# Forgetting-attention scores in two rounded passes with stacked halves, values of both heads together, and finer waits on the tensor engine

## The edit

Queries and keys of a forgetting pair are scaled once into `q32` and `k32`, rounded by ScalarE, and their low parts taken by VectorE. A head's scores become two rounded matmuls a block: `qhh` (high queries twice) against `khl` (high and low keys stacked), and `qlc` (low queries, and -8 in the other half) against `kgh` (high keys, and the gate sum as high and low part). Blocks are at least 256 columns wide, and the mask is added once a block. The first pair's two panels trade places in the stream with the last two retention-gate panels. Both heads' values follow head 1's transposes, and the score wait names the head. Several waits and the order of a few steps in the hybrid layers change too.

```diff
 KF = F // P
 RH, RDK = 4, 128
 FH, FDH = 8, 64
-FF_W = FDH + FH
+FF_LOW = 32
+FF_W = FDH + FF_LOW + FH
 FF_COLS = KD * FF_W + P - FF_W
+GATE_ROWS = (0, FF_LOW, FDH, FDH + FF_LOW)
 MH, M_NOPE, M_ROPE, M_V, QR, KVR = 4, 64, 32, 64, 256, 128
...
+        FOX_AT = ((3, 256), (3, 0), (2, 0), (4, 0))
+        HALVES = (slice(0, FDH), slice(FDH, P))
+        VALUES_AT = ((2, 0), (5, 2 * P))
...
             def retention(l, idx):
-                def head(h, first):
+                def head(h, first, last_head=False):
                     it = l * RH + h
                     at = idx.fours(h)
                     if first:
+                        pe.wait_ge(*rg.at(l * RH + RH - 2, "T"))
+                    col_panel(bank[0][:], at)
+                    if first:
                         pe.wait_ge(*rg.at(l * RH + RH - 1, "T"))
-                    col_panel(bank[0][:], at)
-                    if not first:
+                    else:
                         ret_turn(it - 1)
...
                 head(0, True)
-                with pe.Fori(1, RH) as h:
+                with pe.Fori(1, RH - 1) as h:
                     head(h, False)
+                head(RH - 1, False, True)
             def fox_scores(it, e):
+                pe.wait_ge(*fx_p.at(it, ("KA", "KB")[e]))
+                pe.wait_ge(*fx_r.at(it, ("GA", "GB")[e]))
                 for qt in range(TT):
-                    b, c = HEAD_AT[qt]
+                    b, c = FOX_AT[qt]
                     n = (qt + 1) * P
-                    pe.matmul(bank[b][:, c:c + n], fq[:, e, qt * P:n], fk[:, e, 0:n], start=True, stop=False)
-                    last = pe.matmul(bank[b][:, c + n - P:c + n], ident16[:], causal, start=False, stop=True)
+                    cols = max(n, 2 * P)
+                    pe.matmul(bank[b][:, c:c + cols], qhh[:, e, qt * P:n], khl[:, e, 0:cols], start=True, stop=False)
+                    pe.matmul(bank[b][:, c:c + cols], qlc[:, e, qt * P:n], kgh[:, e, 0:cols], start=False, stop=False)
+                    for masked in ((0,), (), (), (1, 2, 3))[qt]:
+                        b, c = FOX_AT[masked]
+                        c += masked * P
+                        last = pe.matmul(bank[b][:, c:c + P], ident16[:], causal, start=False, stop=True)
                 last.then_inc(fx_s[e].sem, 1)
             def fox_values(it, e, v):
                 for qt in range(TT):
                     for j in range(qt + 1):
                         blk = FIRST_BLOCK[qt] + j
-                        last = pe.matmul(bank[5][:, 2 * P + qt * FDH:2 * P + (qt + 1) * FDH],
-                                         fpt[:, blk * P:(blk + 1) * P], v_fox[:, j, v(e)], start=j == 0, stop=j == qt)
+                        b, c = VALUES_AT[e][0], VALUES_AT[e][1] + qt * FDH
+                        last = pe.matmul(bank[b][:, c:c + FDH], fpt[:, e, blk * P:(blk + 1) * P], v_fox[:, j, v(e)],
+                                         start=j == 0, stop=j == qt)
                 last.then_inc(fx_v[e].sem, 1)
...
+                    if first:
+                        pe.wait_ge(*ret_end.at(l * RH + RH - 1, "G0"))
                     col_panel(bank[0][:], at)
                     if not first:
                         fox_turn(it - 1, 1)
                     pe.wait_ge(*fx_x[0].at(it, "X"))
                     transposes(fp[:, 0, :], fx_t[0].sem)
                     fox_scores(it, 1)
-                    fox_values(it, 0, v)
-                    if not first:
+                    if first:
+                        pe.wait_ge(*ret_end.at(l * RH + RH - 1, "G1"))
+                    else:
                         pe.wait_ge(*fx_l.at(it - 1, "YL"))
                     col_panel(bank[1][:], at + 1)
                     pe.wait_ge(*fx_x[1].at(it, "X"))
-                    pe.wait_ge(*fx_o[0].at(it, "O"))
+                    pe.wait_ge(*fx_c[0].at(it, "E2"))
+                    pe.wait_ge(*fx_o[0].at(it, "E"))
                     transposes(fp[:, 1, :], fx_t[1].sem)
+                    fox_values(it, 0, v)
+                    fox_values(it, 1, v)
                     if not last_pair:
-                        pe.wait_ge(*fx_q.at(it + 1, "KB"))
+                        pe.wait_ge(*fx_o[0].at(it, "O"))
                         fox_scores(it + 1, 0)
-                    fox_values(it, 1, v)
-                pe.wait_ge(*ret.at(l * RH + RH - 1, "G1"))
                 col_panel(bank[0][:], idx)
                 ret_turn(l * RH + RH - 1)
                 col_panel(bank[1][:], idx + 1)
                 pe.wait_ge(*ret_y.at(l * RH + RH - 1, "Y"))
-                pe.wait_ge(*fx_q.at(l * pairs, "KB"))
                 pe.wait_ge(mask_set, 2)
                 fox_scores(l * pairs, 0)
                 pair(0, True, False)
...
-                        gate_in.at(gate0 + 4, "G"), gn.at(m, "C"), sb_act.at(m * BH + BH - 1, "O"))
+                        gate_in.at(gate0 + 4, "G"), gate_in.at(gate0 + 5, "G"), sb_act.at(m * BH + BH - 1, "O"))
...
                     else:
                         pe.wait_ge(*gn.at(m, "SUM"))
-                        pe.wait_ge(*gate_in.at(m * KD + KD - 3, "G"))
+                        pe.wait_ge(*sb_dve.at(m * BH + 2, "T"))
                         for t in range(TT):
-                            last = pe.matmul(bank[7][:, t:t + 1], cgs[:, t * P:(t + 1) * P], ones[:, 0:1],
+                            last = pe.matmul(bank[4][:, t:t + 1], cgs[:, t * P:(t + 1) * P], ones[:, 0:1],
                                              start=True, stop=True)
                         last.then_inc(gn_pe.sem, 1)
+                        fill(m, 12)
                     if h:
                         pe.wait_ge(*sb_act.at(it - 1, "O"))
                     stick_values(m, h)
                                                 y[:, t, c * P:(c + 1) * P], ident)
                     last.then_inc(gn_pe.sem, 1)
-                fill(m, 12)
                 pe.wait_ge(*sb_dve.at(m * BH + BH - 1, "T"))
+                pe.wait_ge(*gn.at(m, "C"))
                 turn(y_swa, 0)
...
-                for t in range(TT):
+                for group in (0,), (1,), (2, 3):
                     for j, k in enumerate(READY):
                         at, c = w0 + KD // 2 + j // 2, slice(j % 2 * S, (j % 2 + 1) * S)
-                        if t == 0 and j % 2 == 0:
+                        if group == (0,) and j % 2 == 0:
                             panel_ready(at)
-                        last = by_token(bank[OUT_BANKS[1][t]][:], t, k, ygh, ygl, at, c, j == 0, j == KD - 1)
+                        for t in group:
+                            last = by_token(bank[OUT_BANKS[1][t]][:], t, k, ygh, ygl, at, c, j == 0, j == KD - 1)
+                            if t < TT - 1 and j == KD - 1:
+                                last.then_inc(out_pe.sem, 1)
                         if t == TT - 1 and j % 2 == 1:
                             last.then_inc(panel_done, 1)
-                        if m < DEPTH - 1 and t >= 2 and j == KD // 2 - 1:
-                            turn_next(t - 2)
-                    if t < TT - 1:
-                        last.then_inc(out_pe.sem, 1)
+                        if m < DEPTH - 1 and t == TT - 1 and j in (1, 5):
+                            turn_next(j // 4)
                 if m == DEPTH - 1:
                     return
                 first, rest = range(KD // 2), range(KD // 2, KD)
-                for t, tiles, turned in ((0, first, 2), (1, first, None), (0, rest, None), (1, rest, 3),
-                                         (2, range(KD), None), (3, range(KD), None)):
+                for t, tiles, turned in ((0, first, None), (1, first, None), (0, rest, None), (1, rest, 2),
+                                         (2, range(KD), 3), (3, range(KD), None)):
                     pe.wait_ge(*next_lo.at(t, "B"))
                     for k in tiles:
...
-                with act.Fori(1, RH) as h:
+                with act.Fori(1, RH - 1) as h:
                     head(h, False)
+                head(RH - 1, False)
+                for shift in range(2):
+                    fox_queries(l * (FH // 2), shift)
+                for e in range(2):
+                    fox_keys(l * (FH // 2), e)
                 ret_out(l * RH + RH - 1, RH - 1)
+            def fox_queries(it, shift):
+                act.wait_ge(*fx_q.at(it, "Q"))
+                for e in range(2):
+                    act.activation(qhh[HALVES[e ^ shift], e, :], q32[HALVES[e], :], ACT.Copy).then_inc(fx_r.sem, 1)
+            def fox_keys(it, e):
+                act.wait_ge(*fx_q.at(it, "K"))
+                for dst in khl, kgh:
+                    act.activation(dst[HALVES[e], e, :], k32[HALVES[e], :], ACT.Copy).then_inc(fx_r.sem, 1)
...
                 act.wait_ge(*fx_t[e].at(it, "T0"))
-                if e:
-                    act.wait_ge(*fx_v[0].at(it, "P"))
-                elif not first:
-                    act.wait_ge(*fx_v[1].at(it - 1, "P"))
```

(199 more changed lines are left out.)

15 lines of the change are left out of this document (7 added, 8 removed).

## What the kernel has to compute

```python
def forgetting_attention(q, k, v, log_f):
    c = jnp.cumsum(log_f, axis=-1)
    scale = d ** -0.5
    def block(i):                       # 128 queries
        logits = jnp.einsum('bhqd,bhkd->bhqk', qb, k).astype(jnp.float32) * scale
        logits = logits + (cb[..., :, None] - c[..., None, :])
        logits = jnp.where(kpos[None, :] <= qpos[:, None], logits, -1e30)
        p = jax.nn.softmax(logits, axis=-1)
        return jnp.einsum('bhqk,bhkd->bhqd', p.astype(v.dtype), v)

def mixing_sublayer(h, ...):
    rq, rk, rv, rg, fq, fk, fv, ff, gate_r, gate_f = split_cols(h @ w_in)
    # retention: 4 heads of 128, rotated queries and keys, then a norm, silu(rg) and w_o_ret
    log_f = jax.nn.log_sigmoid((ff + b_forget).astype(jnp.float32))
    fox = forgetting_attention(to_heads(fq, 8), to_heads(fk, 8), to_heads(fv, 8), log_f)
    merged = sigmoid(gate_r) * y_ret + sigmoid(gate_f) * (from_heads(fox) @ w_o_fox)
    return merged @ w_out
```

## The kernel as it stood

| | |
|---|---|
| time, median of three | 2929.7 us (2928.54 to 2934.29) |
| the profiled execution: its own time, its span | 2927.72 us, 2925.9 us |
| PE (TensorE) busy | 2886.0 us, 99% of the span |
| DVE (VectorE) busy | 1426.3 us, 49% |
| ACT (ScalarE) busy | 987.3 us, 34% |
| granted TensorE clock, mean | 0.994 |
| the chain that ended last | PE 95%, DVE 2%, ACT 2%, issue 1% |
| scores matmuls (`L670`), values matmuls (`L680`) | 128 and 320 records, each in both mixing sublayers |
| TensorE waited at `L871` (stick-breaking values) for ACT | 7.3 us, 4 times |
| TensorE waited at `L504` for DVE's `tk` (start of retention) | 1.6 us, 2 times |

### Its profile

One profiled execution on the slowest core, in us unless ns is written; L12 is line 12 of the kernel. 1 busy time (PEld: TensorE's weight loads), 2 busy tenths in 40 slices (PEclk: granted clock), 3 DMA queues, 4 the chain that ended last, 5 costly groups with the idle time before them and its releaser, 6 DMA issues.

```text
span 2925.9 us, 35738 instructions
## 1 busy us (share of the span) xinstructions
PE 2886.0 (99%) x13370; PEld 2366.1 (81%) x13370; DVE 1426.3 (49%) x2068; ACT 987.3 (34%) x1546; POOL 0.2 (0%) x4
## 2 busy tenths in 40 slices
PE   9999999999999999999999999999999999999998
PEld 7888888778888888888887878888888877787777
DVE  5444345555554425444254655554433654455455
ACT  4223223333332222233223333332322345544354
POOL 0000000000000000000000000000000000000000
PEclk9999999999999999999999999999999999899999
DMA  4232232112232332322332211223232211132112
GB/s 147 98 100 101 86 119 80 65 51 86 87 102 99 100 101 81 107 95 92 108 113 85 80 51 65 94 94 100 94 102 89 96 58 51 37 99 84 48 44 72
DMA packets 69212, 253.11 MB, mean 87 GB/s; under 512 B 7680, under 2 KB 7808, under 8 KB 68864
## 3 DMA queue, kind: packets, MB, share of 16 engines
q1 hardware_dynamic: 67824, 246.45, 25.3%
q10 hardware_dynamic: 1296, 5.37, 0.5%
HBM read 249.69 MB, written 2.10 MB: 86 GB/s over the span
## 4 chain that ended last, share of the span: by engine, by line
PE 95%; DVE 2%; ACT 2%; issue 1%; DMA 0%; SPq 0%; DVEq 0%; ACTq 0%
PE bank L504 26%; PE bank L506 25%; PE bank L505 25%; PE bank L670 1%; PE bank L680 1%; PE bank L617 1%; PE bank L619 1%; PE bank L618 1%; PE bank L1059 1%; PE bank L1061 1%; PE bank L1060 1%; PE bank L860 1%; PE bank L846 1%; PE bank L871 1%; PE bank L737 1%
## 5 line engine op out<-in xcount | busy, mean ns | idle before, releaser
L504 PE MATMUL bank<-xh,wh 128*128 128x512 f32 x2384 | 941.1, 395 | 6.5 <-DVE start_l L2299 2.0
L506 PE MATMUL bank<-xh,wl 128*128 128x512 f32 x2384 | 930.9, 390 | 0.0
L505 PE MATMUL bank<-xl,wh 128*128 128x512 f32 x2384 | 930.6, 390 | 0.0
L1634 DVE TENSOR_TENSOR wl<-raw,wh 128x1024 fp32r<-128x1024 f32 x460 | 561.0, 1221 | 312.2 <-ACT wh L1172 308.8
L1172 ACT ACTIVATE wh<-raw 128x1024 fp32r<-128x1024 f32 x460 | 482.9, 1052 | 400.5 <-PE bank L506 234.6
L504 PEld LDWEIGHTS bank<-xh,wh 128*128 128x128 f32 x2384 | 449.4, 189 | 103.7 <-issue 5.5
L506 PEld LDWEIGHTS bank<-xh,wl 128*128 128x128 f32 x2384 | 449.1, 188 | 94.6
L505 PEld LDWEIGHTS bank<-xl,wh 128*128 128x128 f32 x2384 | 449.4, 188 | 92.8 <-issue 1.7
L504 PE MATMUL bank<-uh,wh 128*128 (+1 forms) x704 | 274.0, 389 | 0.0
L505 PE MATMUL bank<-ul,wh 128*128 (+1 forms) x704 | 273.9, 389 | 0.0
L506 PE MATMUL bank<-uh,wl 128*128 (+1 forms) x704 | 273.9, 389 | 0.0
(11 more groups left out here) (396 smaller groups left out, 2803.0 us busy)
## 6 DMA issues: line engine op xcount, KB each, us to landing
raw<-stream SPq DMA_DIRECT2D x460, 512.0 KB, 3.2
x<-x_t SPq DMA_DIRECT2D x4, 512.0 KB, 7.6
dec<-decay ACTq DMA_DIRECT2D x2, 1024.0 KB, 6.7
out<-x SPq DMA_DIRECT2D x4, 512.0 KB, 2.6
rp<-rope ACTq DMA_DIRECT2D x2, 512.0 KB, 7.8
g_post<-rows ACTq DMA_DIRECT2D x2, 512.0 KB, 3.6
cst<-const SPq DMA_DIRECT2D x1, 708.5 KB, 10.3
ffraw<-ff_w ACTq DMA_DIRECT2D x2, 316.0 KB, 9.7
```

The source lines that it names most:

```text
L504: pe.matmul(o, wh[:, s, c], rhs_h, start=first, stop=False)
L505: pe.matmul(o, wh[:, s, c], rhs_l, start=False, stop=False)
L506: return pe.matmul(o, wl[:, s, c], rhs_h, start=False, stop=last)
L1634: dve.tensor_tensor(wl[:, at.slot, :], raw[:, at.raw, :], wh[:, at.slot, :].bitcast(F32), ALU.subtract).then_inc(split_lo, 1)
```

## A guess before measuring

TensorE, busy for 99% of the span, was taken to bound the kernel. The terms 17 + 6 + 1 + 3.5 - 1 made 26.5 us less, so 2903 us was predicted, range 2894 to 2914.

## On the chip

Change in run time: -1.5%.

The kernel after takes 2891.48 us (median of four, 2889.18 to 2892.89); the kernel before, timed beside it, 2931.99 us (2928.54 to 2939.31). The ratio is 0.9854, with a 95% interval of 0.9838 to 0.9871. That is 1.5% faster, and outside the range of the prediction on the fast side.

The account below looks back on a forecast made before the run.

Parts of the forecast that it names:

- terms for the mixing sublayers: Mixing sublayers: 17 us from scores, 6 from pair waits, 1 from the wait for tk, less 1 for head 1's softmax.
- term for the hybrid layers: Hybrid layers: reordering attacks waits of 4.8 us at L1059 and 7.3 at L871; 3 to 4 us counted, 3.5 summed.
- The other hybrid wait that was counted: Hybrid layers: the 4.8 us wait at L1059, attacked by reordering and expected to return partly elsewhere.
- The saving in the scores: Forgetting heads' scores on TensorE: from 2.55 us to about 1.5 a head, 17 us over 16 heads.
- The waits of the forgetting pairs: Forgetting pairs: first-pair waits of 3.7 us and later key waits of 2.5 us should both vanish, 6 us.
- The tighter softmax: Head 1 of a forgetting pair: only a 5.6 us panel covers its softmax; should just fit, 1 us taken back.
- The strongest way to the other side: Forgetting heads: roundings make TensorE wait 1.8 us more before 16 transposes, costing 29 us, near 2933; slower had chance 0.03.
- The start of retention: Mixing sublayers: the wait for tk was to go mostly, 1 us less.

## Review

### Why the time fell by 40 us and not by 26.5

**The main cause.** The change is two gains of about 20 us each. With the hybrid layers put back as they were, and only the mixing sublayers changed, the kernel took 2911.6 us, against 2931.6 before and 2891.5 with everything. The prediction's terms for the mixing sublayers came to 23 us, which was 3 too many; its term for the hybrid layers was 3.5 us, where 20 came, and this is what carried the time out of the range. In the mixing sublayers TensorE has less work and no waits from the first forgetting scores on (95.6 to 84.8 us, twice); how that splits into work and waits is read from the traces, as no run takes back one of them alone. In the hybrid layers it has the same work, but its short waits in the stick-breaking stage, for ScalarE's exponential ahead of a head's values, are gone, and with them the stretches at a lower granted clock that followed (80.1 and 75.1 us to 67.8 and 67.8). Two of the hybrid edits taken back one at a time, the early exponential and the early column sums, cost 13.4 and 5.1 us of these 20.

**The step that failed.** The prediction counted 3 to 4 us for the hybrid waits: it took 4.8 and 7.3 us of idle time from the list of waits, supposed that such waits partly return elsewhere, and booked nothing for what they bring behind them. The measured gain of these edits is 15 us by the two traces and 20 us by the medians. Two things were wrong with the term:

- The listed idle time is not the cost of a wait. With ScalarE's exponential put back behind its other steps, TensorE again waited 1.38 us ahead of the first head's values, and the stage took 6.6 us more in each layer, since the granted clock, the share of TensorE's full clock that the profile shows, was 0.59 over the next 12.5 us; the kernel took 2904.9 us, 13.4 us more. When 13 useless matmuls filled that wait, the clock stayed at 1.00 and the kernel took 2892.5 us. The fall to the lower of the clock's two levels, 1.2 GHz of 1.2 and 2.4, was therefore caused there by TensorE's standing still, and it was the larger part of the loss. The Trainium skill, in "TensorE: Matmul & The Clock Gate", section "What's actually happening", says that a hardware monitor sets the clock by how busy the engine has recently been; these two runs, the wait empty and the wait filled, agree. A wait does not always bring the fall: behind 1.37 us at the same place in the second layer of the kernel before, the clock stayed at 1.00.
- All the listed idle time of the stick-breaking stage was won, not half of it. Its four waits are 1.38 and 2.26 us in the first layer and 1.37 and 2.26 us in the second, 7.3 us; the two stages gained 19.6 us, so the 12.3 us left over lie behind them, nearly all of it slow running. With the column sums and the gate panel put back in their old order, so that no panel covers the last exponential, its wait of 2.26 us returned and each stage took 5.7 us more in the trace. In the time that was 5.1 us only, less than the 11.3 us of the two stages: the rest of the traced span was 3.9 us shorter, for reasons left open, and the traced execution was the slowest of its four.

The other hybrid wait that was counted, 4.8 us for low weight panels, was not won. All four of its waits lie between the two hybrid layers, at the products that follow the first layer's output projection. After, TensorE waits there twice for the next layer's input, 2.0 us each, and the stretch from the start of the first output projection to the next layer's first column panels takes 73.7 us, 1.5 more than before.

**The saving in the scores** was sized nearly right: two rounded matmuls a block were to take the place of one unrounded one. A head was to fall from 2.55 us to 1.5 and fell to 1.65, and eight heads of a sublayer from 20.7 to 13.1 us: 15 us in all, for 17 expected. The 0.15 us a head that is missing lies in the two blocks of 256 columns, 0.08 us in the first matmul of each: it starts 0.20 us ahead of its partner behind work of another kind, where two such matmuls in a row stand 0.12 us apart. The four passes of the old scores are seen in their rows (0.91 us for 512 columns, 4 times 0.23). "FP8 and Floating Point Precision" of the Trainium skill, section "TensorE Precision Notes", also counts four for true float32.

**The waits of the forgetting pairs** went as forecast: the 3.7 us ahead of the first scores and the 2.5 us ahead of later ones are gone, and so is a wait of 0.7 us ahead of the last values of each sublayer. **The tighter softmax** of head 1, for which 1 us was taken back, cost nothing: in the first pair its exponentials end at 583.7 us and its transposes start at 585.0, and the trace shows no wait ahead of any of the 16 heads' transposes. The strongest way to the other side, a wait of 1.8 us ahead of each of them, did not happen for that reason.

**The start of retention** was forecast 1 us shorter and became longer: a wait of 3.7 us at the first retention scores of each sublayer, where three waits had made 2.1. Putting the old waits back there changed nothing (2891.2 us): three waits of 0.8, 0.8 and 2.5 us replaced one of 3.7. Most of the lengthening is VectorE's extra work on the gate sums, 1.8 us of rounding and subtracting ahead of the first rotated keys. VectorE's timeline after shows it:

```profile
453.69 0.43 DVE L2461 CAST kgh<-cum 104x512 fp32r<-104x512 f32 x1
454.15 1.40 DVE L2465 TENSOR_TENSOR cum<-cum,kgh 8x512 f32<-8x512 f32 x2
```

With these steps narrowed to 8 columns, which leaves the other gate sums unsplit, the wait fell to 2.4 us and the kernel took 2885.4 us. In the full kernel the granted clock behind the wait was 0.51 over 6 us in the first sublayer:

```profile
465.00:471.00 6.00, 5.24 (x11) 3.29 (x12) 2.99 (x4) 1.06 (x1) 0.00 (x0) 0.51 0.54 175
```

The stretch from the forget gates to the first forgetting scores lost its old wait at those scores (4.0 us in two sublayers) and is still 2.0 us longer in all, so 6.0 us were taken back.

**A second giveback** was not foreseen either, and is read from the trace alone, since no run isolates it. The output projection now does the last two token tiles together, so both are finished at the same moment. From the start of TensorE's last matmul to the end of the span it is 7.4 us before and 9.5 us after (and 7.4 us with the hybrid layers put back as they were), because the last tile's scaling and addition stand behind those of the tile before. This is 2.1 of the 3.5 us by which the stretch from the start of this projection to the end grew. The end of the trace before and of the trace after:

```profile
2918.51 0.39 PE L1061 MATMUL bank<-wl,ygh 128*128 128x512 f32 x1
...
2920.24 1.41 DVE L2243 SCALAR_TENSOR_TENSOR hn<-bank,zinv,g_post 128x512 f32<-128x512 f32 x2
2921.68 1.23 DVE L2248 TENSOR_TENSOR x<-x,hn 128x1024 f32<-128x1024 f32 x1
```

```profile
2881.57 0.39 PE L1092 MATMUL bank<-wl,ygh 128*128 128x512 f32 x1
...
2882.62 1.41 DVE L2343 SCALAR_TENSOR_TENSOR hn<-bank,zinv,g_post 128x512 f32<-128x512 f32 x2
2884.06 1.22 DVE L2348 TENSOR_TENSOR x<-x,hn 128x1024 f32<-128x1024 f32 x1
...
2885.40 1.41 DVE L2343 SCALAR_TENSOR_TENSOR hn<-bank,zinv,g_post 128x512 f32<-128x512 f32 x2
2886.84 1.23 DVE L2348 TENSOR_TENSOR x<-x,hn 128x1024 f32<-128x1024 f32 x1
```

**What stays open.** The medians differ by 40.5 us and the two traced spans by 34.8. The mean granted clock on record for each run points to the reason. The kernel before ranged over 14 us in all its runs, from 2926.4 us at a mean clock of 0.995 to 2940.5 us at 0.990; 0.005 of 2930 us is 14.7 us, an estimate that covers about the whole range. With the hybrid layers as before and the mixing sublayers new it still ranged over 14 us (2904.8 at 0.994, 2918.7 at 0.989), and the kernel after over 4 (0.995 to 0.997). This fits hybrid layers before that lose a changing amount to the clock. The traced executions of these two kernels are not their slow ones: 2927.7 us with a median of 2932.0, and 2907.7 with one of 2911.6. Why the clock falls behind one wait and not behind another of the same length stays open.

### What to carry to other kernels

Where TensorE is busy for 99% of the span, a wait of 1 to 4 us is to be priced from start to start of the same work up to where the granted clock is full again, and not by the idle time listed: 1.4 us cost 6.6 here. Look for such waits where an engine does a deferrable step ahead of the one that TensorE needs, and where a panel could be moved to cover a wait. And price what new preparation does to the chain that runs just then: 1.8 us of VectorE's work came back as a wait at a place that the change hardly touched.

### What the runs showed of the hardware

- Behind waits of the same length the clock fell in one place and not in another. Behind 1.38 us it fell in the first hybrid layer before, and behind 1.37 us it did not in the second; in the kernel with the late exponential it fell in both. Behind 2.37 us at the first retention scores it was 0.66 in one sublayer and 1.00 in the other.
- 13 matmuls of 256 columns with an unused result, 1.56 us from start to start, held the clock at 1.00 over the next 12.5 us and were worth 4.9 us in each layer.
- A rounded matmul of 256 columns follows another after 0.12 us, one of 512 columns after 0.23 us: down to that width the time goes by columns.
